# Seven products for eight in two blocks of five feed-forward contractions

**Profiler page.** One profiled execution on the slowest core, in us unless ns is written; L12 is line 12 of the kernel. 1 busy time (PEld: TensorE's weight loads), 2 busy tenths in 40 slices (PEclk: granted clock), 3 DMA queues, 4 the chain that ended last, 5 costly groups with the idle time before them and its releaser, 6 DMA issues.

```text
span 1741.1 us, 24237 instructions
## 1 busy us (share of the span) xinstructions
PE 1728.5 (99%) x9535; PEld 1499.9 (86%) x9535; DVE 1262.9 (73%) x1602; ACT 1002.9 (58%) x1245; POOL 59.2 (3%) x95
## 2 busy tenths in 40 slices
PE   9999999999999999999999999999999999999998
PEld 8888998888888888888888888888888988888887
DVE  6766777766677666876667898867666898876665
ACT  6544657644467444754457866464446965565444
POOL 7200000000000000000001000000000000000000
PEclk9999999999999999999999999999999999999999
DMA  7755535665555655465645554356555554446552
GB/s 244 243 190 191 170 122 169 215 218 192 193 169 177 210 186 183 138 207 188 192 145 189 186 169 145 122 185 219 191 193 170 160 180 132 138 166 213 189 185 89
DMA packets 211564, 311.65 MB, mean 179 GB/s; under 512 B 6434, under 2 KB 166112, under 8 KB 211360
## 3 DMA queue, kind: packets, MB, share of 16 engines
q1 hardware_dynamic: 207472, 303.84, 53.1%
q0 software_dynamic: 3712, 6.44, 1.3%
q10 hardware_dynamic: 304, 0.33, 0.1%
HBM read 309.54 MB, written 1.05 MB: 178 GB/s over the span
## 4 chain that ended last, share of the span: by engine, by line
PE 91%; ACT 4%; DVE 3%; issue 1%; DMA 0%; SPq 0%; DVEq 0%; ACTq 0%
PE psD L1942 28%; PE psA L1831 27%; PE psA L1836 14%; PE psA L1909 3%; PE psA L1924 3%; PE psA L1775 3%; PE psA L1942 2%; PE psD L2228 2%; PE psA L1928 1%; PE psA L1913 1%; PE psA L1780 1%; PE psA L2012 1%; ACT hi L455 1%; PE psD L2165 1%; PE psD L2012 1%
## 5 line engine op out<-in xcount | busy, mean ns | idle before, releaser
L924 DVE TENSOR_TENSOR lo<-raw,hi 128x2048 fp32r<-128x2048 f32 x285 | 650.6, 2290 | 171.1 <-ACT hi L455 170.2
L455 ACT ACTIVATE hi<-raw 128x2048 fp32r<-128x2048 f32 x285 | 542.5, 1909 | 77.0 <-PE psD L1942 33.6
L1831 PE MATMUL psA<-xT,hi 128*128 128x512 f32 x2094 | 501.1, 390 | 0.1
L1831 PEld LDWEIGHTS psA<-xT,hi 128*128 128x128 f32 x2094 | 387.2, 188 | 76.9 <-DVE xT L957 0.3
L1836 PEld LDWEIGHTS psA<-xT,lo 128*128 128x128 f32 x2112 | 271.9, 191 | 11.8 <-issue 0.5
L1836 PE MATMUL psA<-xT,lo 128*128 128x256 f32 x2112 | 276.8, 283 | 0.1
L1942 PE MATMUL psD<-hi,prod_hi 128*128 128x512 f32 x544 | 173.6, 393 | 1.3 <-issue 1.3
L1942 PE MATMUL psD<-hi,prod_lo 128*128 128x512 f32 x544 | 171.9, 390 | 0.0
L1942 PE MATMUL psD<-lo,prod_hi 128*128 128x512 f32 x544 | 142.3, 389 | 0.0
L593 ACT ACTIVATE scr<-psA 128x512 f32<-128x512 f32 x66 | 39.4, 596 | 165.5 <-PE psA L1836 165.5
L608 ACT ACTIVATE prod_hi<-scr 128x512 fp32r<-128x512 f32 x66 | 41.7, 632 | 157.8 <-DVE scr L1306 157.8
(11 more groups left out here) (306 smaller groups left out, 1912.3 us busy)
## 6 DMA issues: line engine op xcount, KB each, us to landing
raw<-in_w_in SPq DMA_DIRECT2D x48, 1024.0 KB, 5.2
raw<-in_ffn_w_up SPq DMA_DIRECT2D x43, 1024.0 KB, 5.3
raw<-in_ffn_w_gate SPq DMA_DIRECT2D x43, 1024.0 KB, 5.4
raw<-in_ffn_w_down SPq DMA_DIRECT2D x43, 1024.0 KB, 4.9
raw<-in_w_gate SPq DMA_DIRECT2D x22, 1024.0 KB, 5.4
raw<-in_w_up SPq DMA_DIRECT2D x22, 1024.0 KB, 5.3
raw<-in_w_down SPq DMA_DIRECT2D x22, 1024.0 KB, 4.9
raw<-in_lru_w_in SPq DMA_DIRECT2D x10, 1024.0 KB, 5.3
```

Of the source, the lines that this page charges most:

```text
L455: act.activation(hi[:, n % RING, :], raw_of(n), ACT.Copy).then_inc(hi_ready, 1)
L924: dve.tensor_tensor(lo[:, n % RING, :], raw_of(n), hi[:, n % RING, :].bitcast(F32), ALU.subtract).then_inc(lo_ready, 1)
L1831: pe.matmul(psA[:, bank + f, :], w_hi[:, k, f * P:(f + 1) * P], xT[:, k].rearrange("p e s -> p (e s)"), start=(k == 0), stop=False)
```

**Timings so far.**

| | before |
|---|---|
| time, median of three runs (lowest to highest) | 1742.56 us (1741.95 to 1742.88) |
| the profiled execution's own time | 1742.88 us |
| its span in the profile | 1741.1 us |
| TensorE matmuls busy | 1728.5 us, 99% |
| VectorE busy | 1262.9 us, 73% |
| ScalarE busy | 1002.9 us, 58% |
| granted TensorE clock, mean | 0.999 |

**Computes.**

```python
def swiglu(x, w_gate, w_up, w_down):      # as the stages use it
    return (silu(x @ w_gate) * (x @ w_up)) @ w_down

h = h + 0.5 * swiglu(rms_norm(h, ffn1_norm[i]), ...)   # stages 0 and 2
h = h + 0.5 * swiglu(rms_norm(h, ffn2_norm[i]), ...)   # stages 1 and 3
x = x + (silu(h @ w_gate[layer]) * (h @ w_up[layer])) @ w_down[layer]   # stages 4 and 5
```

**Modification.** In feed-forward stages 1 to 5, the down blocks of chunks 7 and 8 are no longer contracted as two-by-two block products with eight products, but with seven (Winograd's form of Strassen's scheme): the four 128 x 128 quarters of a chunk's product and the four 128 x 512 quarters of its weights are combined into seven operands each. VectorE makes the sums of both sides. The weight operands are two ring blocks, of 2048 and of 1536 columns, the token operands a tile of 1792 columns, and each of them is split in hi and lo as before. Three of the results go straight to banks of `psD`; four are added up over both chunks in the banks of `psA`, combined with `parts_joined` and added to `h` by `parts_added`. The order of the stage's end becomes: gates and ups of chunks 7, 8 and 9, the two seven-product blocks (each as two units, of 12 and 9 matmuls), the down block of chunk 6, gates and ups of chunk 10, and the down blocks of chunks 9 and 10. The loads of the two weight blocks go to places in the scratch. The cut diff shows ScalarE's, then VectorE's, then TensorE's part (some lines are moved to the left).

```diff
+WIDE, TALL = 3 * 512, 7 * P
+SEVEN = {f: 2 for f in range(1, 6)}
+SEVEN_AT = {f: (8704, (12288, 14336), (16384, 17920)) for f in SEVEN}
+PAIR_LAST = CH - 3
...
+    def seven_high(k):
+        act.wait_ge(seven_summed, seven_before[f] + k + 1)
+        x_hi, _, x = tall(f, k)
+        act.activation(x_hi, x, ACT.Copy).then_inc(seven_hi, 1)
...
+        for c in range(m + 1, CH - 1):
+            split_to(n)
+            gate_half(n + 1)
+            n += 1
+            split_to(n)
+            silu(c0 + c, c)
+            if c > m + 1:
+                seven_high(c - m - 2)
+            up_half(n + 1)
+            n += 1
+        for k in range(q):
+            split_to(n)
+            if k == 0:
+                prod_high(p0 + m + 1, CH - 2, (m + 1) % 2)
+            n += 1
+            split_to(n)
+            n += 1
+        act.wait_ge(block_used, n)
+        act.activation(parts(f)[:, 0, :], psA[:, 0, :], ACT.Copy).then_inc(parts_out, 1)
+        split_to(n)
+        n += 1
...
+    def seven_gated(k):
+        c = m + 1 + k
+        dve.wait_ge(silu_ready, c0 + c + 1)
+        dve.wait_ge(up_summed, c0 + c + 1)
+        x = tall(f, k)[2]
+        step(dve.tensor_tensor(x[:, 0:2 * S], sil[:, c % 2, :], span(up[:, c % 2]), ALU.mult))
+        settle()
+        x = x.rearrange("p (m s) -> p m s", m=7)
+        step(dve.tensor_tensor(x[:, 5, :], x[:, 0, :], x[:, 1, :], ALU.subtract))
+        settle()
+        step(dve.tensor_tensor(x[:, 1, :], x[:, 1, :], x[:, 3, :], ALU.add))
+        settle()
+        step(dve.tensor_tensor(x[:, 4, :], x[:, 1, :], x[:, 0, :], ALU.subtract))
+        settle()
+        dve.tensor_tensor(x[:, 6, :], x[:, 2, :], x[:, 4, :], ALU.subtract).then_inc(seven_summed, 1)
+    def weight_sum(k, i):
+        _, raws, wides = SEVEN_AT[f]
+        w, to = view(raws[k], 4, 512), view(wides[k], 3, 512)
+        if i == 0:
+            dve.wait_ge(seven_landed[k], 16 * seven_count[f, k])
+            dve.tensor_tensor(w[:, 1, :], w[:, 1, :], w[:, 0, :], ALU.subtract).then_inc(first_sum, 1)
+        if i == 1:
+            dve.wait_ge(first_sum, seven_before[f] + k + 1)
+            step(dve.tensor_tensor(to[:, 0, :], w[:, 3, :], w[:, 1, :], ALU.subtract))
+            settle()
+        if i == 2:
+            dve.tensor_tensor(to[:, 1, :], to[:, 0, :], w[:, 0, :], ALU.subtract).then_inc(sums_ready, 1)
+        if i == 3:
+            dve.tensor_tensor(to[:, 2, :], w[:, 2, :], to[:, 0, :], ALU.subtract).then_inc(sums_ready, 1)
+    def seven_low(k):
+        dve.wait_ge(seven_hi, seven_before[f] + k + 1)
+        x_hi, x_lo, x = tall(f, k)
+        dve.tensor_tensor(x_lo, x, x_hi.bitcast(F32), ALU.subtract).then_inc(seven_lo, 1)
+    def parts_joined(n):
+        u = parts(f)
+        dve.wait_ge(parts_out, sum(1 for g in SEVEN if g <= f))
+        dve.wait_ge(block_used, n)
+        for to, bank, x in ((1, 3, 0), (2, 2, 1), (3, 1, 1), (4, 1, 2)):
+            if to in (2, 4):
+                dve.wait_ge(parts_summed, 4 * seven_nth + to - 1 - (to == 4))
+            dve.tensor_tensor(u[:, to, :], psA[:, bank, :], u[:, x, :], ALU.add).then_inc(parts_summed, 1)
+    def parts_added():
+        dve.wait_ge(parts_summed, 4 * seven_nth + 4)
+        for t, c, at in ((0, 0, 0), (0, 1, 3), (1, 0, 2), (1, 1, 4)):
+            step(dve.scalar_tensor_tensor(h[:, t, half_of[c]], parts(f)[:, at, :], col(FACTOR + t), h[:, t, half_of[c]], ALU.mult, ALU.add))
...
+    if q:
+        if m % 2 == 0:
+            split_to(n)
+            weight_sum(0, 0)
+            weight_sum(0, 1)
+            gate_sum(c0 + m, m)
+            scaled_gate(c0 + m, m)
+            n += 1
+            split_to(n)
+            for i in (2, 3):
+                weight_sum(0, i)
+            weight_sum(1, 0)
+            up_sum(c0 + m, m)
+            n += 1
+            split_to(n)
+            gated(c0 + m, p0 + m, m)
+            weight_sum(1, 1)
+            weight_sum(1, 2)
+            n += 1
+        for c in range(m + 1, CH - 1):
+            split_to(n)
+            if c > m + 1:
+                seven_gated(c - m - 2)
+            else:
+                weight_sum(1, 3)
+            gate_sum(c0 + c, c)
+            scaled_gate(c0 + c, c)
+            n += 1
+            split_to(n)
+            up_sum(c0 + c, c)
+            if c > m + 1:
+                seven_low(c - m - 2)
+            n += 1
+        for k in range(q):
+            split_to(n)
+            if k == 0:
+                multiplied(c0 + CH - 2, CH - 2)
+            n += 1
+            split_to(n)
+            if k == 0:
+                prod_low(p0 + m + 1, CH - 2, (m + 1) % 2)
+            n += 1
+        parts_joined(n)
+        split_to(n)
+        n += 1
     for b in range(4):
         if b < 2:
             split_to(n)
         if b == 0:
+            if q:
+                parts_added()
             gate_sum(c0 + CH - 1, CH - 1)
             scaled_gate(c0 + CH - 1, CH - 1)
...
+    def seven(n_at, n, k, products):
+        w_hi, w_lo = (v[:, n % RING, :].rearrange("p (m d) -> p m d", d=512) for v in (hi, lo))
+        x_hi, x_lo = (v.rearrange("p (m s) -> p m s", m=7) for v in tall(f, k)[:2])
+        pe.wait_ge(hi_ready, n_at)
+        pe.wait_ge(seven_lo, seven_before[f] + k + 1)
+        for to, x, w in products:
+            own = to in (M1, M5, M6, M7)
+            if own and k == 0:
+                pe.wait_ge(up_summed if to in (M6, M7) else gate_summed, c0 + CH - 1)
+            pe.matmul(bank(to), x_hi[:, x, :], w_hi[:, w, :], start=(own and k == 0), stop=False)
+            pe.matmul(bank(to), x_lo[:, x, :], w_hi[:, w, :], start=False, stop=False)
+        pe.wait_ge(lo_ready, n_at)
+        for to, x, w in products:
+            own = to in (M1, M5, M6, M7)
+            last = pe.matmul(bank(to), x_hi[:, x, :], w_lo[:, w, :], start=False, stop=(own and k == q - 1))
+        last.then_inc(block_used, 1)
+    M1, M5, M7, M6 = range(4)
+    C11, C12, C21 = range(4, 7)
+    def bank(to):
+        return psD[:, to - 4, :] if to >= 4 else psA[:, to, :]
...
+    if q:
+        if m % 2 == 0:
+            gates(n + 1, n, c0 + m)
+            ups(n + 2, n + 1, c0 + m)
+            down(n + 3, n + 2, p0 + m, m - 1)
+            n += 3
+        for c in range(m + 1, CH - 1):
+            gates(n + 1, n, c0 + c)
+            ups(n + 2, n + 1, c0 + c)
+            n += 2
+        for k in range(q):
+            seven(n + 1, n, k, ((M1, 0, 0), (C11, 2, 2), (C12, 6, 3), (M5, 1, 1)))
+            seven(n + 2, n + 1, k, ((C21, 3, 2), (M6, 4, 0), (M7, 5, 1)))
+            n += 2
+        down(n + 1, n, p0 + m + 1, m)
+        n += 1
+        nth = sum(1 for g in SEVEN if g < f)
+        pe.wait_ge(parts_summed, 4 * nth + 4)
     gates(n + 1, n, c0 + CH - 1)
     ups(n + 2, n + 1, c0 + CH - 1)
-    pe.wait_ge(prod_lo_ready, c0 + CH - 1)
+    pe.wait_ge(prod_lo_ready, p0 + CH - 1 - q)
     if nxt[0] == "ple":
         pe.wait_ge(gate_summed, c0 + CH)
         pe.wait_ge(p_loaded, 16 * (nxt[2] + 1))
@@ -2144,10 +2458,11 @@
             for k in range(2):
                 last = turn(psA[:, 1, k * S + t * P:k * S + (t + 1) * P], view(PTOK, T, S), k, t)
         last.then_inc(turned, 1)
-    x, y = ((prod_hi[:, c % 2], prod_lo[:, c % 2]) for c in (CH - 2, CH - 1))
-    contract_last(n + 2, x, y, psD, y_ready_at=c0 + CH, nxt=nxt)
```

More of the change, by code:

```diff
@@ L113, in build @@
         level_mask = sb("level_mask", [P, len(LEVELS), P], U8)
+        seven_x = {}
+        for f, q in SEVEN.items():
+            with ExitStack() as inner:
+                inner.enter_context(nc.sbuf_tensor(f"seven_gap{f}", [P, SEVEN_AT[f][0]], F32))
+                seven_x[f] = inner.enter_context(nc.sbuf_tensor(f"seven_x{f}", [P, 2 * TALL * q], F32R))
         scr = sb("scr", [P, SCRATCH])
@@ L187, in build @@
         stored = sem("stored")
+        seven_landed = [sem(f"seven_landed{i}") for i in range(3)]
+        first_sum, sums_ready = sem("first_sum"), sem("sums_ready")
+        seven_summed, seven_hi, seven_lo = sem("seven_summed"), sem("seven_hi"), sem("seven_lo")
+        parts_out, parts_summed = sem("parts_out"), sem("parts_summed")
         def columns(w, c, n=FC):
@@ L200, in rows, with width_of, slot_of, free_at @@
             return w[c * 2 * P:(c + 1) * 2 * P, :].rearrange("(k p) n -> p k n", p=P)
+        seven_unit, ring_at, ring_unit = {}, {}, []
         def raw_of(n):
-            return view(EARLY[n - RAW], BW) if n in (RAW, RAW + 1) else raw[:, n % RAW, :]
+            if n in seven_unit:
+                f, k, second = seven_unit[n]
+                _, raws, wides = SEVEN_AT[f]
+                return view(wides[k % len(wides)], WIDE) if second else view(raws[k % len(raws)], BW)
+            return view(EARLY[n - RAW], BW) if n in (RAW, RAW + 1) else raw[:, slot_of(n), :]
+        def width_of(n):
+            return WIDE if n in seven_unit and seven_unit[n][2] else BW
+        def slot_of(n):
+            return ring_at[n] % RAW
         def landed_at(n):
```

(224 more changed lines are left out.)

15 lines of the change are left out of this document (8 added, 7 removed).

**Forecast.** The prediction took TensorE to bound the kernel where the change acts. From 1742.6 us it took 6.8 for dropped matmuls and added 23.5 of waits in five stages: 1759 us, range 1746 to 1769.

**Outcome.** Change in run time: +0.28%.

| | before | after |
|---|---|---|
| time, median of ten runs each (lowest to highest) | 1742.59 us (1741.8 to 1743.05) | 1747.66 us (1746.23 to 1748.34) |
| profiled execution, its span | 1742.88, 1741.1 us | 1746.45, 1744.7 us |
| matmuls | 9535 | 9505 |
| VectorE busy | 1262.9 us | 1340.9 us |
| ScalarE busy | 1002.9 us | 1023.8 us |

The kernel became slower by 5.1 us, a ratio of 1.0028 (95% interval 1.002 to 1.0037). It has 30 matmuls fewer and takes longer.

The account below looks back on a forecast made before the run.

Parts of the forecast that it names:

- TensorE bounds the stage, and removed matmuls come off the path: In the changed feed-forward stages: TensorE runs without gaps, so 30 dropped matmuls save 6.8 us, 1.37 us a stage.
- The weight sums fit into VectorE's gaps: VectorE's added sums of the weight quarters fit into its idle gaps; no separate size was given.
- Chunks 8 and 9 bring VectorE 2.7 us of token sums and a 2.0 us low part, and overfill it: With no down block between these chunks, VectorE has some 11.7 us of work for 11.1 us of TensorE.
- A wait of 2.4 us for the second block's second unit: After the last up block: the second seven-product block's second half can start at 9.9 us; TensorE reaches it at 7.5.
- A wait of 2.3 us at the joins: At the stage's end: VectorE finishes four joins at 19.7 us; TensorE, through its next two blocks at 17.4, waits.
- the prediction's chain: After the last up block: successive VectorE and ScalarE sums, low parts, splits and joins, lasting until 19.7 us.
- The sum: Over five changed stages: waits of 4.7 us a stage, 23.5 in all, against 6.8 us saved, giving 1759 us.
- The price by width: New work estimated from 2048- and 512-wide times: VectorE 2.0 us at 1792 columns, 1.7 at 1536, 0.42 at 256.

**Why the prediction was wrong in size and right in direction.**

**The main cause of the measured outcome:** a handover between ScalarE and VectorE behind the last up block ahead of the seven-product blocks makes the joins late (VectorE's additions that put the partial results together), and TensorE waits for them. ScalarE's copy of chunk 9's product stood in its order ahead of the split of the second seven-product block's second unit. ScalarE waited 2.96 us for the product, VectorE then 2.07 us for the split, and TensorE 1.24 us in each of five stages for the joins and some 0.4 us inside the seven-product units. With that one copy moved behind the split the kernel took 1739.0 us instead of 1747.7, and was 0.2% faster than the kernel before. With only the joins moved ahead of one split it took 1742.2 us.

The Trainium skill says on the page "TensorE: Matmul & The Clock Gate", in the section "Architectural detail: the array is 16× 32×32, not 1× 128×128", that the queues of ScalarE and VectorE are strictly first in, first out. The trace agrees: the split's input and its place in the ring of `hi` buffers were there (with the copy moved, the split began at 1696.03 us, 1.8 us before VectorE began the product), and it still stood behind a copy that waited 2.96 us.

Point by point:

- **TensorE bounds the stage, and removed matmuls come off the path.** Right. But the 1.37 us a stage was counted at the pace of an ordinary down block, 0.228 us a matmul. Where nothing waits, the 42 matmuls took 9.80 us, 0.233 each, so the form gives 1.14 us a stage, 5.7 in five.
- **The weight sums fit into VectorE's gaps.** Right: the blocks into which they fall (gate and up of chunk 6, down of chunk 5, gate of chunk 7) take 5.46 to 5.57 us, as such blocks do elsewhere.
- **Chunks 8 and 9 bring VectorE 2.7 us of token sums and a 2.0 us low part, and overfill it.** This is the step that failed. The token tile was read as 1792 columns wide. It is 896, seven operands of 128; 1792 is its high and low half together, and the section on the change states it wrongly too. The low part took 1.08 us, ScalarE's high part 0.94 instead of 1.7. A small sum has 128 columns and took 0.29 us; it was priced at 0.42 for 256. VectorE was busy 8.34 and 8.71 us in the two chunks' gate and up blocks, which take 11.1 us a chunk; 11.7 had been forecast. It was not behind at the last up block: it sat idle for 2.13 us there, waiting for ScalarE to take the up block out of `psA`. The 11.7 us were not the sum of the prices named either: 0.7 and four times 0.42 are 2.4 us of token sums and not 2.7, and with the low part, two splits of 2.3 and three instructions of 0.69 us that every chunk has, that is 11.1, just full.
- **A wait of 2.4 us for the second block's second unit.** Right place and right reason (the copy ahead of the split, in ScalarE's order), wrong size: the unit's high half was there 7.6 us after the last up block and not 9.9, and TensorE came to it at 7.7. The wait that shows is for the unit's low half (a step of 0.52 us where 0.23 is usual), for which the prediction had no term. All waits within the units were 10.23 - 9.80 = 0.43 us.
- **A wait of 2.3 us at the joins.** Right place, half the size: the joins ended 16.9 us after the last up block, not 19.7, and TensorE waited 1.24 us, and lost 0.13 at the restart. With the measured lengths put in for its own, the prediction's chain (taking out the up block, sum, low part, split, product, high part, split, then split, low part, two splits, four joins) ends at 17.2 us. So the chain was right, and the doubled width is most of the error.
- **The sum.** Forecast was 4.7 us of waits against a gain of 1.37 a stage, +16.7 us in five (1759.3, given as 1759). Measured were 0.43 + 1.24 + 0.13 = 1.80, and 0.06 in the gate blocks, against 1.14: +0.72 us a stage, 3.6 in five, and 0.4 in stage 2. That 1747.7 us lies just inside the stated 1746 to 1769 is owed to the width of that range and not to the sum.
- **What stays open.** From the first changed stage to the end, the profiled run of the change lost 4.2 us against the one before; with the copy moved it gained 4.3, with the joins moved 1.5, with both moves 4.5. The medians say 5.1 lost, and 3.3, 0.2 and 3.2 gained. So each changed kernel is 0.9 to 1.3 us slower than its trace from there on accounts for. On the way to the first changed stage the four profiled runs are between 0.6 us ahead of the one before and 0.9 behind it, so single runs do not show where that time goes.

The price by width was sound; the width was not. A straight line through VectorE's times in the kernel before, 0.69 us at 512 columns and 2.30 at 2048, gives 1.09 us at 896 and 1.76 at 1536, and the trace has 1.08 and 1.76. The Trainium skill, "VectorE: DVE Perf Modes", section "⚠️ The TRN2 errata — SBUF-src ops pay a fixed extra latency per instruction", gives (N + 151) / 0.96 ns for an fp32 add of two tensors of N columns. An estimate by it is 1.09 us for 896 columns and 1.76 for 1536. The subtractions in the trace agree, with 1.08 and 1.76.

**What to carry to other kernels.**

When an engine that runs in program order has an instruction that waits for a late producer, look at what stands behind it: a split that could run may be held up, and the producer may in turn need that split. In this kernel moving one copy of 0.63 us was worth 8.6 us. And before new work is priced by its width, work the width out from the tile's shape; here a factor of two in the token operands was most of the error.

**What the runs showed of the hardware.**

The 42 seven-product matmuls start 0.233 us apart also where nothing waits (9.80 us), and those of the down block right behind them 0.228 (24 in 5.48 us), at the same granted clock of 1.00 and the same 128 x 512 shape. The first stretch has a DMA share of 0.00 and the second 0.71, and VectorE and ScalarE are busier in the first. None of these sets the pace alone: in the trace of the change, the 16 matmuls of the same shape that open chunk 9's up block (from 1692.75 to the start of its low half at 1696.40) start 0.228 us apart, without DMA traffic and with the two engines as busy:

```profile
1692.75:1696.40 3.65, 3.65 (x18) 3.01 (x17) 3.51 (x7) 2.99 (x4) 0.00 (x0) 1.00 0.00 0
```

(length, then TensorE's matmuls, weight loads, VectorE, ScalarE, GpSimd, granted clock, DMA share, GB/s.) The order of banks and operands differs too and was not varied, so the cause stays open; it costs 0.22 us a stage.
